# More rows for the expert gathers, later hand-overs from PE, and a signal for every second expert's sum

## The edit

The v rows get up to 12 places more: the three slots of the weight ring, four rows each, during experts 62 to 245 (slot 2) or 62 to 167 (slots 1 and 0). The diagonals get 8 more from expert 76. `rotate` gives each expert the place that was used longest ago. PE counts finished pairs of experts in place of experts. The sum of the second tile has banks of its own (6 and 7), the weights of u and q2 are loaded once their slots are given back, and the work between the experts has other places: what PE hands to ACT is read six experts later, and DVE reads the first tile's sum at expert 14 of the second tile. A wait in `dot_expert` guards the 16 columns of the dot products.

```diff
+SPILL = {2: (62, 246), 1: (62, 168), 0: (62, 168)}
-SUM_BANK = 2
+SPILL_LAST = {2: ("turn", ("ada", 11, 0)), 1: ("group", ("wqb", 7)), 0: ("group", ("wq", 11))}
+ND, MORE_DIAG = 8, 76
-META_AT, META_READ = 33, 36
-H0_AT, H0_READ = (37, 40), (40, 43)
-U0_AT = {47: 0, 50: 1, 53: 2, 56: 3}
-Q20_AT = {62: 0, 65: 1, 68: 2, 71: 3}
-COLUMN_LAG = 3
-LN0_AT = {96: 0, 98: 1, 100: 2, 102: 3}
+READ_LAG = 6
+META_AT = 43
+H0_AT = (50, 51)
+U0_AT = {58: 0, 62: 1, 66: 2, 70: 3}
+Q20_AT = {76: 0, 80: 1, 84: 2, 88: 3}
+LN0_AT = {84: 0, 88: 1, 92: 2, 96: 3}
...
+def rotate(first, more):
+    at, before, turn = [], [], []
+    last, uses = {}, {}
+    for e in range(TT * EXPERTS):
+        places = first + [k for lo, hi, ks in more if lo <= e < hi for k in ks]
+        k = min(places, key=lambda k: (last.get(k, -1), k))
+        at.append(k)
+        before.append(last.get(k))
+        turn.append(uses.get(k, 0))
+        last[k], uses[k] = e, uses.get(k, 0) + 1
+    return at, before, turn
+V_AT, V_BEFORE, V_TURN = rotate(list(range(NV)), [(lo, hi, range(NV + 4 * r, NV + 4 * r + 4))
+                                                  for r, (lo, hi) in sorted(SPILL.items())])
+SPILL_DONE = {r: 1 + max(e for e in range(TT * EXPERTS) if (V_AT[e] - NV) // 4 == r) for r in SPILL}
+D_AT, D_BEFORE, _ = rotate(list(range(ND)), [(MORE_DIAG, TT * EXPERTS, range(ND, 2 * ND))])
+def sum_bank(e):
+    return 2 if e < EXPERTS else 6
+def pairs(experts):
+    return (experts + 1) // 2
...
+                if c in (LAST_ADA + 1, LAST_ADA + 2):
+                    sp.wait_ge(flag("pair_summed"), pairs(SPILL_DONE[SLOT[c]]))
...
             def gather_v(e):
-                r, k, slot = e // ROUTE, e % ROUTE, e % NV
-                if e >= NV:
-                    pool.wait_ge(flag("expert_summed"), e - NV + 1)
+                r, k, slot = e // ROUTE, e % ROUTE, V_AT[e]
+                if V_BEFORE[e] is not None:
+                    pool.wait_ge(flag("pair_summed"), pairs(V_BEFORE[e] + 1))
+                elif slot >= NV:
+                    kind, last = SPILL_LAST[(slot - NV) // 4]
+                    if kind == "turn":
+                        turn_wait(pool, *last)
+                    else:
+                        group_wait(pool, *last)
...
             def sum_expert(e):
-                mm.then_inc(flag("expert_summed"), 1)
+                if e % 2:
+                    mm.then_inc(flag("pair_summed"), 1)
...
-            pe.wait_ge(flag("sum_read"), 1)
             for e in range(EXPERTS):
                 sum_expert(EXPERTS + e)
...
                 if e == min(U0_AT):
+                    pe.wait_ge(flag("sum_read"), 1)
...
-                if e >= 8:
-                    act.wait_ge(flag("expert_summed"), e - 7)
-                act.activation(diag[:, e % 8, :], ident[:, :], ACT.Copy,
+                if D_BEFORE[e] is not None:
+                    act.wait_ge(flag("pair_summed"), pairs(D_BEFORE[e] + 1))
+                elif D_AT[e] >= ND:
+                    group_wait(act, "ada", 11)
+                act.activation(diag[D_AT[e]], ident[:, :], ACT.Copy,
...
             def dot_expert(e):
+                if e >= TOPK:
+                    dve.wait_ge(flag("diag_full"), e - TOPK + 1)
...
-                if e == 1:
+                if e == 14:
                     read_sum(0)
-                if ROUTE_PIECES <= e < ROUTE_PIECES + 9:
-                    first_tile_input(e - ROUTE_PIECES)
+                if 21 <= e < 27:
+                    first_tile_input(e - 21)
+                if 40 <= e < 43:
+                    first_tile_input(e - 34)
```

More of the change, by code:

```diff
@@ L183 @@
 for _i in range(4):
-    NARROW.update({("u0", _i): (6, 7), ("q20", _i): (6, 7), ("k20", _i): (0, 1)})
+    NARROW.update({("u0", _i): (2, 3), ("q20", _i): (2, 3), ("k20", _i): (0, 1)})
 GROUP_BANK, GROUP_USE = {}, {}
@@ L313, in build, with v_row @@
         rows = G[:, :].rearrange("p (s n) -> p s n", s=NU + NV)
-        u_rows, v_rows = rows[:, 0:NU, :], rows[:, NU:NU + NV, :]
+        u_rows = rows[:, 0:NU, :]
+        def v_row(e):
+            k = V_AT[e]
+            if k < NV:
+                return rows[:, NU + k, :]
+            return ring[:, (k - NV) // 4, D * ((k - NV) % 4):D * ((k - NV) % 4 + 1)]
         h2_rows = [psum[:, b:b + 2, :].rearrange("p b n -> p (b n)") for b in H2_BANK]
-        diag = modr[:, 0:D].rearrange("p (s n) -> p s n", s=8)
+        diag = [modr[:, P * i:P * (i + 1)] for i in range(ND)]
+        diag += [vec[:, 2 * D + P * i:2 * D + P * (i + 1)] for i in range(ND)]
         peer_out = modr[:, D:2 * D]
@@ L376, in build @@
         u_full = [sem(f"u_full{i}") for i in range(NU)]
-        v_full = [sem(f"v_full{i}") for i in range(NV)]
+        v_full = [sem(f"v_full{i}") for i in range(NV + 4 * RING)]
         S_ = {}
@@ L453, in summed_wait @@
         def summed_wait(eng, t):
-            eng.wait_ge(flag("expert_summed"), EXPERTS * (t + 1))
+            eng.wait_ge(flag("pair_summed"), pairs(EXPERTS * (t + 1)))
         def tile_range(t):
@@ L505, in _ @@
                     sp.wait_ge(flag("down_used"), b - (len(CHUNKS) - 8) + 1)
-                if c == LAST_ADA + 3:
+                if c == LAST_ADA + 1:
                     turn_read_wait(sp, "sc", TT - 1, 3)
@@ L514, in _ @@
                     sp.dma_start(bc_raw, T["s5_bc"]).then_inc(flag("in_bc"), 16)
-                    sp.wait_ge(flag("expert_summed"), TT * EXPERTS - LATE_LOAD)
+                if c in (LAST_ADA + 1, LAST_ADA + 2):
+                    sp.wait_ge(flag("pair_summed"), pairs(SPILL_DONE[SLOT[c]]))
+                if c == LAST_ADA + 3:
+                    sp.wait_ge(flag("pair_summed"), pairs(TT * EXPERTS - LATE_LOAD))
                 dst = slots[SLOT[c]][:, 0:kt * n].rearrange("p (k n) -> p k n", k=kt)
@@ L591, in gather_v @@
                 pool.indirect_dma_start(
-                    v_rows[:, slot, :], None, T["peer_v"],
+                    v_row(e), None, T["peer_v"],
                     bass.IndirectOffsetOnAxis(ap=expert_idx[:, r % 2, k:k + 1], axis=0),
@@ L974, in sum_expert @@
             def sum_expert(e):
-                slot = e % NV
-                pe.wait_ge(v_full[slot], 16 * (e // NV + 1))
+                pe.wait_ge(v_full[V_AT[e]], 16 * (V_TURN[e] + 1))
                 pe.wait_ge(flag("diag_full"), e + 1)
                 for half in range(2):
-                    mm = pe.matmul(psum[:, SUM_BANK + half, :], diag[:, e % 8, :],
-                                   v_rows[:, slot, 512 * half:512 * (half + 1)],
+                    mm = pe.matmul(psum[:, sum_bank(e) + half, :], diag[D_AT[e]],
+                                   v_row(e)[:, 512 * half:512 * (half + 1)],
                                    start=(e % EXPERTS == 0), stop=(e % EXPERTS == EXPERTS - 1))
-                mm.then_inc(flag("expert_summed"), 1)
+                if e % 2:
+                    mm.then_inc(flag("pair_summed"), 1)
             in2_chunks = {}
@@ L1563, in _ @@
                     read_ada(ADA_AT[e - 3])
-                if e - 1 in LN0_AT:
-                    i = LN0_AT[e - 1]
+                if e - READ_LAG in LN0_AT:
+                    i = LN0_AT[e - READ_LAG]
                     read_turn(vec[:, 512 * i:512 * (i + 1)], turn_bank("ln0", i, 0), "ln0", i, 0)
-                if e == 70:
+                if e == 92:
+                    read_wait(act, "ada", 11)
                     keep_rows(1)
@@ L1576, in _ @@
                 weigh_expert(EXPERTS + e)
-                if e == 26:
+                if e == 29:
                     act.wait_ge(flag("me_var"), 1)
@@ L1581, in _ @@
                     ln_root(0, "l0")
-                if e == META_READ:
+                if e == META_AT + READ_LAG:
                     to_features("meta", 0, 0, META)
[L1584 to L1589, removed]
+                if e - READ_LAG in H0_AT:
+                    to_features("h0", 0, META, parts=(H0_AT.index(e - READ_LAG),))
+                if e - READ_LAG in U0_AT:
+                    read_columns("u", 0, U0_AT[e - READ_LAG])
+                if e - READ_LAG in Q20_AT:
+                    read_columns("q2", 0, Q20_AT[e - READ_LAG])
                 if e % ROUTE == 12 and e < 3 * ROUTE:
                     softmax_exp(4 + e // ROUTE + 2)
-                if e == 76:
+                if e == 68:
                     act.wait_ge(flag("in_dt"), 16)
                     act.activation(s5_dt[:, :], s5_dt[:, :], ACT.Exp).then_inc(flag("s5_dt_exp"), 1)
-                if e == 94:
+                if e == 88:
                     act.wait_ge(flag("s5_args"), 1)
@@ L2093, in route_piece @@
                         pick[:, 1, cols]).then_inc(flag("idx_ready"), 1)
+                elif i == 20:
                     dve.wait_ge(flag("top_exp"), n + 1)
                     dve.tensor_reduce(rsm[:, 2 + h0:2 + h1], top[:, hs, :], X, ALU.add)
-                elif i == 20:
+                elif i == 21:
```

(37 more changed lines are left out.)

## The computation

```python
def expert_chunk(args):                  # once for each tile of 128 tokens
    xc, ic, gc = args
    u = jnp.take(u_tab, ic, axis=0)      # 128 rows of 1024 floats for each token
    a = jnp.einsum('chkd,cd->chk', u, xc)
    wgt = gc * jax.nn.gelu(a)
    vv = jnp.take(v_tab, ic, axis=0)
    return jnp.einsum('chk,chkd->cd', wgt, vv)
# then x + gate2 * (these sums), a layer norm with 16 meta tokens ahead, and h @ w_in of block two
```

## Baseline

| | |
|---|---|
| median of 3 runs | 1427.67 us (1427.3 to 1430.6) |
| profiled execution, its own time | 1432.44 us |
| its span in the profile | 1430.7 us |
| PE busy | 1236.5 us (86%) |
| DVE busy | 860.7 us (60%) |
| GpSimd (POOL) busy | 514.2 us (36%) |
| ACT busy | 420.8 us (29%) |
| gathers' DMA queue | 271.09 MB, 50.1% of 16 engines' span |

### Its profile

One profiled execution on the slowest core, in us unless ns is written; L12 is line 12 of the kernel. 1 busy time (PEld: TensorE's weight loads), 2 busy tenths in 40 slices (PEclk: granted clock), 3 DMA queues, 4 the chain that ended last, 5 costly groups with the idle time before them and its releaser, 6 DMA issues.

```text
span 1430.7 us, 14256 instructions
## 1 busy us (share of the span) xinstructions
PE 1236.5 (86%) x4539; PEld 655.9 (46%) x4539; DVE 860.7 (60%) x1726; ACT 420.8 (29%) x1126; POOL 514.2 (36%) x578
## 2 busy tenths in 40 slices
PE   7999976989877686687779778699999999999997
PEld 2676543655322232232335222284444444999443
DVE  2446487364664564677646647638999442667445
ACT  2213242433443242343433333432222411222000
POOL 1000066555666676666666666500211100000000
PEclk9999999999999899899989988999999999999999
DMA  9897599999999999999999999944333423445440
GB/s 349 292 333 259 191 367 346 393 332 399 358 406 373 348 377 369 364 365 372 359 363 363 384 368 354 374 148 166 119 118 118 162 88 130 172 170 178 176 176 30
DMA packets 130794, 397.32 MB, mean 278 GB/s; under 512 B 10380, under 2 KB 11788, under 8 KB 130463
## 3 DMA queue, kind: packets, MB, share of 16 engines
q0 software_dynamic: 74448, 271.09, 50.1%
q1 hardware_dynamic: 54404, 120.14, 23.4%
q10 hardware_dynamic: 1868, 5.18, 1.0%
HBM read 395.32 MB, written 1.05 MB: 277 GB/s over the span
## 4 chain that ended last, share of the span: by engine, by line
PE 49%; DVE 11%; POOL 10%; issue 9%; DMA 7%; another core or an unknown queue 5%; DVEq 4%; ACT 3%; ACTq 0%; POOLq 0%
PE psum L668 18%; PE psum L980 9%; PE psum L1264 6%; PE psum L1303 6%; POOL gathered L591 5%; POOL gathered L577 5%; DMA gathered<-in_peer_u_dram,expert_idx 4%; DVE work L1765 3%; DVE gathered L2110 3%; DMA gathered<-in_peer_v_dram,expert_idx 2%; DVE work L2399 2%; DVEq L2112 2%; DMA weight_ring<-in_w_in_dram 2%; PE psum L776 2%
## 5 line engine op out<-in xcount | busy, mean ns | idle before, releaser
L980 PE MATMUL psum<-gathered,modr 128*128 128x512 f32 x1024 | 508.5, 635 | 159.7 <-DMA gathered<-in_peer_v_dram,expert_idx 64.5
L2110 DVE CUSTOM_DVE_ANT_0 gathered<-gathered,psum 128x1024 f32<-128x1024 f32 x256 | 311.5, 1217 | 187.2 <-DMA gathered<-in_peer_u_dram,expert_idx 161.3
L980 PEld LDWEIGHTS psum<-gathered,modr 128*128 128x128 f32 x1024 | 189.4, 198 | 454.2 <-issue 307.1
L577 POOL DMA_INDIRECT gathered<-in_peer_u_dram,expert_idx x256 | 243.6, 952 | 253.7 <-DVE expert_idx L1773 167.6
L591 POOL DMA_INDIRECT gathered<-in_peer_v_dram,expert_idx x256 | 241.5, 943 | 177.1 <-issue 67.0
L668 PE MATMUL psum<-weight_ring,featT 128*128 128x512 f32 x384 | 172.6, 603 | 1.7 <-ACT featT L1355 1.7
L1518 ACT ACTIVATE gel<-dots 128x1 f32<-128x1 f32 x256 | 50.9, 199 | 256.2 <-issue 161.1
L1765 DVE TENSOR_TENSOR work<-work 128x1088 f32<-128x1088 f32 (+4 forms) x107 | 99.9, 951 | 34.1 <-ACT work L1618 18.1
L668 PE MATMUL psum<-featT,weight_ring 128*128 128x128 f32 (+2 forms) x768 | 110.5, 300 | 8.5 <-issue 6.2
L668 PEld LDWEIGHTS psum<-featT,weight_ring 128*128 128x128 f32 x768 | 103.1, 194 | 25.3 <-issue 19.1
L668 PEld LDWEIGHTS psum<-weight_ring,featT 128*128 128x128 f32 x384 | 71.9, 192 | 92.8 <-issue 90.6
(11 more groups left out here) (365 smaller groups left out, 1374.2 us busy)
## 6 DMA issues: line engine op xcount, KB each, us to landing
weight_ring<-in_w_in_dram SPq DMA_DIRECT2D x13, 2048.0 KB, 7.9
weight_ring<-in_ada_w_dram SPq DMA_DIRECT2D x10, 2048.0 KB, 12.7
weight_ring<-in_w_up_dram SPq DMA_DIRECT2D x8, 2048.0 KB, 8.6
weight_ring<-in_w_down_dram SPq DMA_DIRECT2D x8, 2048.0 KB, 7.6
weight_ring<-in_peer_wq_dram SPq DMA_DIRECT2D x3, 2048.0 KB, 13.5
gathered<-in_ada_w_dram SPq DMA_DIRECT2D x2, 2048.0 KB
gathered<-in_w_in_dram SPq DMA_DIRECT2D x2, 2048.0 KB
gathered<-in_peer_u_dram,expert_idx POOLq DMA_INDIRECT x256
```

Source lines behind the costliest of these rows:

```text
L577: pool.indirect_dma_start(u_rows[:, slot, :], None, T["peer_u"], bass.IndirectOffsetOnAxis(ap=expert_idx[:, r % 2, k:k + 1], axis=0),).the ...
L980: mm = pe.matmul(psum[:, SUM_BANK + half, :], diag[:, e % 8, :], v_rows[:, slot, 512 * half:512 * (half + 1)], start=(e % EXPERTS == 0), s ...
L2110: dve.tensor_tensor_reduce(u_rows[:, slot, :], u_rows[:, slot, :], h2_rows[t], 1.0, 0.0, ALU.mult, ALU.add, dots[:, col:col + 1])
```

## Forecast, written ahead of the run

The prediction took the gathers to bound the kernel from about 400 to 923 us (369 GB/s, DMA share 0.97). It summed 1428 - 21 (fewer stops) + 3 (coarser signal) = 1410 us, range 1388 to 1428.

## On the chip

Run time stayed within half a per cent, up by 0.36%.

The changed kernel takes 1435.75 us (median of 30 runs, 1428.12 to 1443.17); the kernel before, run alongside on the same chips, takes 1431.17 us. The ratio is 1.0036, 95% interval 1.0022 to 1.0051: a small loss, where 1410 us were forecast.

A forecast was written before the change was run, and what follows sets the result against it.

The forecast's parts named there:

- its gain of 21 us: From about 400 to 923 us: 193 MB at 384 GB/s take 502 us instead of 523, a gain of 21.
- The step that failed: Before v gathers, 400 to 923 us: up to 12 more v rows remove most of 67 us of stops.
- PE no longer waits there for the read of the first sum: At the change of tile: PE's wait for the read of the first sum goes; no size of its own.
- The conversion at 384 GB/s (523 us to 502): Gathers, 400 to 923 us: 193 MB move at the rate of full engines after a stop, taking 502 us.
- The coarser signal on seven rows, forecast at 3 us: Before expert 62, v keeps seven rows and half its gathers wait for one more sum: 3 us added.
- The moved weights of u and q2, forecast at nothing: Weights load after expert 168, some 18 experts before their use: nothing added.
- After the gathers nothing moves: The part of the kernel behind the gathers: no change in time.
- The way to the other side that was named: DMA's 0.97 returns nothing, early stops grow 8 us: 1436 us; slower by over 0.3% had chance 0.08.

## Afterwards

### Why the prediction was wrong

Forecast were 1410 us, faster; measured were 1435.75 us against 1431.17, slower by 0.36% (0.22 to 0.51). In what follows, experts are counted from 0 to 255, and the pace is the time between the starts of two v gathers in the one traced execution of each kernel.

**Main cause.** The change gave the gathers what they were not short of, and charged a coarser signal where they were short. From v gather 72 to 255 the kernel before took 523.6 us and the changed one 524.5, at a DMA share of 0.97 and 0.98. So nothing came back in the middle, where the forecast had put its gain of 21 us. The small loss lies ahead of gather 72 (220.8 us became 231.5 in the traced executions), and the signal for every second expert is enough to make most of it: put alone into the kernel before, it took 1436.1 us, 1.0027 of that kernel's time (1.0008 to 1.0047).

**The step that failed: that the stops before v gathers are for want of v rows, so that with more rows most of these 67 us go and 21 us come back.** The forecast read GpSimd's waits on v, part of them put to PE's sums, as full buffers. But in the kernel before all 24 stops of 1 us and more from expert 62 on end 4.6 to 13.5 us after the sum that they ask for, and at the end of the one that ends at 549 us one of seven rows was in use. What was late were PE's signals: 20 of these stops end with three or more raises of the count within 0.6 us, though PE finishes a sum every 2.9 us on average. The three things this step joined come apart in the runs: the stops on v, the rows, and the pace.

- More rows: the stops on v fell from 67.1 to 46.0 us, and those on u rose from 10.8 to 32.4; together 77.9 and 78.4. With 7, 11 or 19 rows the part from 72 to 255 took 523.6, 520.4 and 524.5 us. Most of the new stops on u are late signals too: of 13 stops of 1 us and more before u, nine end 1.9 to 7.2 us after the dot product that they ask for, and four 0.3 us after it.
- Six tiny memsets per expert in the old kernel, which slow GpSimd's issue by 0.10 us for each pair of gathers, took the stops on v down to 6.6 us (and 7.0 put to nothing) without a row more, and the part took 527.7 us. Had the stops set the pace, 488 us is the estimate: some 53 us of stops less and 18 us of slower issue more than 523.6.
- With half of PE's sums left out the stops on v were 11 us, those on u 50.9, and the part 519.0 us. With half of each dot product left out it was 525.0; with u's gathers held to three experts in flight, 529.2.

Experts 72 to 168, with the change of tile among them, took 271 to 278 us in all eleven kernels measured, so it brought nothing that can be seen that PE no longer waits there for the read of the first sum. A stop that is taken away returned as another in these runs, before u or in GpSimd's own issue.

The Trainium skill, "Perfetto Trace Analysis", section "Optimization Strategy", says that the same gap repeating on the engine that should be saturated can mean that there is too little SBUF or PSUM for the next tile. Here such gaps repeated on GpSimd, which feeds the DMA engines, 24 of them in 193 experts, and the trace differs: the asked-for sum was done 4.6 to 13.5 us earlier.

**The conversion at 384 GB/s (523 us to 502)** fell with it. The row it rests on shows 383. The 12 us at 410 GB/s, read as a stretch without a stop (536 to 548 us), hold 3.3 us of the stop that ends at 549.24: DMA stayed full through it and sank behind it. The rate of full DMA engines for some us, 383 or 410 GB/s, was not held on average by any of the kernels tried; the mean of the middle stayed at 365 to 378 GB/s. It isn't the memory's fixed limit either, since with the halved sums DMA gave 410 GB/s for 44 us on end. How such a stretch can end is seen in the changed kernel too: windows of 8 us, then PE's matmuls.

```profile
core 0: us, PE busy (x) PEld busy (x) DVE busy (x) ACT busy (x) POOL busy (x), PEclk, DMA share, GB/s
...
448.00:456.00 8.00, 6.93 (x14) 2.32 (x14) 4.01 (x8) 2.70 (x9) 5.87 (x8) 1.00 1.03 410
456.00:464.00 8.00, 3.21 (x5) 0.86 (x5) 3.88 (x8) 2.70 (x9) 6.17 (x7) 0.93 1.03 410
464.00:472.00 8.00, 3.14 (x4) 0.86 (x3) 4.05 (x8) 0.00 (x0) 5.87 (x8) 0.50 1.03 409
...
480.00:488.00 8.00, 3.24 (x4) 0.86 (x3) 2.38 (x10) 0.00 (x0) 3.21 (x4) 0.50 1.02 409
488.00:496.00 8.00, 5.91 (x7) 2.48 (x8) 5.82 (x25) 4.28 (x13) 3.71 (x4) 0.50 0.50 162
496.00:504.00 8.00, 8.00 (x18) 3.18 (x17) 6.65 (x16) 4.05 (x15) 5.87 (x8) 0.94 0.96 338
```

```profile
453.52 1.98 PE L1029 MATMUL psum<-weight_ring,modr 128*128 128x512 f32 x4 [0.17 <-issue]
...
460.30 0.59 PE L1029 MATMUL psum<-weight_ring,modr 128*128 128x512 f32 x1 [2.21 <-issue]
463.10 1.01 PE L1029 MATMUL psum<-weight_ring,modr 128*128 128x512 f32 x1 [2.21 <-issue]
```

Here, when DMA had been full for some 16 us, PE went from four matmuls in 1.98 us to one every 2.1 to 2.8 us, waiting for nothing that the profile shows. GpSimd then stood still before the v gather of expert 101, which started at 491.38:

```profile
491.38 0.94 POOL L641 DMA_INDIRECT weight_ring<-in_peer_v_dram,expert_idx  x1 [7.26 <-remote]
```

It asked for a sum done at 447.8, 43.6 us earlier. By then DMA was draining, and from 496 us on PE went at its pace again. So in this place more rows let a stretch of full DMA run longer (from 440 to 488 us, where the longest of the kernel before is some 34 us, from 400), and its end cost more: 162 GB/s at a share of 0.50 in the 8 us around it, where the kernel before had 266 at 0.77 in the 8 us behind its stop. A full DMA alone does not do this: from 740 to 760 us in the same trace it moved 410 GB/s at 1.03, and PE was busy 9.43 and 9.12 of each 10 us.

What inside the chip makes PE's signals and starts late stays open, and so does what holds the middle at some 523 us when the stops on v are gone. That the signals come late is shown by the recorded raises; that instructions reach the engines late is argued, not shown. A full DMA can't be the whole reason for late signals either: ahead of expert 62 the kernel before had a share of 0.98, and 30 of 45 recorded raises came on time. The Trainium skill, "Runtime: NRT & Kernel Launch", section "Instruction fetch mechanics", says that each engine's sequencer refills its instruction memory through a DMA queue of its own, at a cost mostly hidden. In this trace 37 packets (0.61 MB) and 40 (0.33 MB) of instruction queues stand beside the gathers' 74448. One of them falls into the slow stretch of 456 to 488 us, at 470.3, and the next starts at 495.0; no run here shows that a refill was the cause.

**The coarser signal on seven rows, forecast at 3 us**, was the right mechanism, sized too small. GpSimd's waits before v at 200 to 400 us (those put to PE and those put to an unknown releaser) are 41.5 us before, 40.9 in the changed kernel with a signal for every expert, but 46.7 with the change and 47.3 with the signal alone. From v gather 0 to 72 the three kernels that count experts took 220.8 to 222.0 us, and the eight that count pairs 220.9 to 232.3, mean 226.7: some 5 us, with a spread between executions. The traced execution of the change, at 231.5, is among the long ones; a kernel that differs from it only in one hidden memset per expert had 220.9.

**The moved weights of u and q2, forecast at nothing**: not settled. With them back in their old place and four added rows in place of twelve, 1431.41 us were measured, ratio 1.0010 (0.9990 to 1.0031), which overlaps the change's interval and contains 1. That kernel keeps the coarser signal; with every expert's signal put back and the loads left moved, 1432.56 us were measured, 1.0019 (0.9999 to 1.0038). So how the loss of the change divides between signal and loads is open.

**After the gathers nothing moves**: right, 508.3 and 508.8 us.

**The way to the other side that was named**, that DMA's 0.97 is all there is and the early stops grow by 8 us, to 1436 us, is nearly what happened: nothing came back, and the early stops grew, by 5.2 us and not 8. That its time fits to 0.3 us is luck, since it starts from 1428 us, and the kernel before takes 1431.17 over more runs. Its reason holds in part only, as stretches of 410 GB/s stand among the 369. It had the evidence of its own row, a share of 0.97, and at 0.08 for slower by over 0.3% was given too small a chance.

### What to carry to other kernels

Before you add buffers for a wait, find out when the work behind the waited-for count was done and how many buffers were in use then: a stop can end with a late signal, and the releaser that a profile names is the event that came last, not always the one that was missed. Where the DMA share is already 0.97, ask what the total of all stops will be after the change, not what one of them weighs: here 77.9 us became 78.4. A coarser signal costs most where buffers are really short, so give the buffers before the signal is thinned, or thin it only where they are given.

### What the runs showed of the hardware

- PE's signals came late and in bundles in the kernel before from expert 62 on, at a DMA share of 0.97: 34 of 146 recorded raises of its count stand within 0.05 us of the end of a sum. Ahead of expert 62, at a share of 0.98, it was 30 of 45.
- In some stretches with DMA at a share of 1.03, PE, ACT and DVE started their instructions late with nothing awaited: in the changed kernel PE one matmul per 2.1 to 2.8 us (456 to 470 us), and with half of PE's sums left out ACT gaps of 3 us and DVE one of 9.8 us (478 to 488 us). It ended as DMA drained. In another stretch at 1.03, at 740 to 760 us of the changed kernel, PE was busy 9.43 and 9.12 of each 10 us.
- TensorE's granted clock followed: PE was busy 3.21 of 8 us at 456 to 464 us, and from 464 to 496 us the clock was 0.50 (1.2 GHz); it was 0.94 in the next 8 us, in which PE worked without pause.
- A memset of 0.12 us per expert vanished in the 0.30 us between two gathers of GpSimd. Six of them added only 0.10 us to a pair of gathers, but also stalls of their own (32.8 us in 51 waits).
